# Three tile groups instead of two between projection and routing in a hybrid encoder layer

### What is the reference?

```python
def trunk_layer(x, ...):                        # D_MODEL 1024, 4 heads of 128
    h = rmsnorm(x) * (1 + sc1) + sh1
    qkv_a, z, a, b, q_b, k_b, v_b = split(h @ w_in)
    o_a, conv_new, s_new = gdn_mixer(...)       # causal conv of width 4, gated delta rule: a state S passes from chunk to chunk
    o_b = diff_attn(...)                        # block-causal: tile t sees the keys of tiles 0..t; the sample sees a cache of 1024
    x = x + g1 * (concat(o_a, o_b) @ w_out)
    h2 = rmsnorm(x) * (1 + sc2) + sh2
    x = x + g2 * peer(h2)
    return x, (k_new, v_new, s_new, conv_new)

def peer(xb):                                   # 16384 experts of one neuron, 8 heads x top 16 = 128 experts per row
    sc = (xb @ w_q) against sub_keys            # w_q 1024 x 2048
    gate, eidx = softmax and indices of the top 16 of each head
    act = gelu(einsum('thkd,td->thk', u_tab[eidx], xb))
    return einsum('thk,thkd->td', gate * act, v_tab[eidx])
```

### What was edited?

Three tiles instead of four go through all stages ahead of the gathers. The other six go in two groups of three, each with a Projection, a Delta, an Attention and a Router stage of its own, woven in one after the other. Tiles 3 to 5 hold no sample tile, so those stages get a form without it; their convolution tail and their state S pass to the second group through scratch memory in DRAM. The slot numbers, the steps between pieces of woven work, and the slots whose v rows VectorE weights (`EVERY`) are set for each group. `Group` has the fields t0, t1, stage, project_at, steps, delta_at, apart, attend_at, base, step, behind, pace, route_at, routes in this order.

```diff
-FRONT = 4
+FRONT = 3
...
-HELD = FRONT
+HELD = 4
...
-PROJECT_AT, DELTA_AT, ATTEND_AT, ROUTE_AT = 115, 221, 334, 477
-EVERY = ((PROJECT_AT, DELTA_AT, 4, (0, 1, 2)), (DELTA_AT, ATTEND_AT, 4, (0,)), (ATTEND_AT, NSLOT * FRONT, 3, (0,)))
+FIRST = Group(3, 6, 2, 88, (2.6, 2.2), 167, 14.4, 251, 16, 4.0, 8.9, 0.6, 338, [(3, 338, 384), (4, 365, 413), (5, 394, 442)])
+LATER = Group(6, 9, 3, 443, (2.5, 2.0), 522, 14.4, 606, 18, 5.4, 9.2, 0.6, 724, [(6, 727, 768), (7, 772, 896), (8, 900, 1024)])
+SECOND = LATER.t0
+EVERY = tuple(x for y in (FIRST, LATER) for x in ((y.project_at, y.delta_at, 4, (0, 1, 2)), (y.delta_at, y.attend_at, 4, (0,)), (y.attend_at, y.route_at, 3, (0,))))
...
-        self.V = m.sb("V", [P, NTILES, 512]) if V is None else V
+        self.V = m.sb("V", [P, t1, 512]) if V is None else V
...
-        return self.at(n, off - 5.8) + 3 * self.step
+        return self.at(n, off) + self.behind
...
-    return t >= FRONT or number(t + 1, 0) <= PROJECT_AT
+    return t >= SECOND or number(t + 1, 0) <= FIRST.project_at
...
-    return FRONT <= t < NT
+    return SECOND <= t < NT
...
+        self.halves = 1 if self.cols <= 512 else 2
+        self.half = self.cols // self.halves
...
+                to = [g["pre"][self.t1 * P:self.t1 * P + 3, :]]
...
+            sp.dma_start(g["state"].rearrange("p (h c) -> p h c", h=H), self.S[:, 0, :, :]).then_inc(s["out_done"], 16)
...
-        with ExitStack() as both:
-            late = Apart(nc, both, m)
-            kept = (late.sb("rows_kept", [P, NTILES - FRONT, 3, H, P]), late.sb("z_kept", [P, NTILES - FRONT, H, P]), late.sb("ab_kept", [P, NTILES - FRONT, 8]))
-            stage(PROJECT_AT, lambda m: Projection(nc, g, d, m, FRONT, 15, (3.3, 2.0), kept))
-            stage(DELTA_AT, lambda m: Delta(nc, g, d, m, FRONT, 14, 14.4, kept))
-        stage(ATTEND_AT, lambda m: Attention(nc, g, d, m, FRONT, NTILES, None, None, 16, 4.7, 0.66))
-        steady = range(FRONT, NTILES)
-        stage(0, lambda m: Router(nc, g, d, m, 2, [(t, max(ROUTE_AT + 5, number(t - 1, 4)), number(t, 0)) for t in steady]))
+
+        def group_of(x):
+            n = x.t1 - x.t0
+            with ExitStack() as both:
+                late = Apart(nc, both, m)
+                kept = (late.sb("rows_kept", [P, n, 3, H, P]), late.sb("z_kept", [P, n, H, P]), late.sb("ab_kept", [P, n, 8]))
+                stage(x.project_at, lambda m: Projection(nc, g, d, m, x.t0, x.t1, 15, x.steps, kept))
+                stage(x.delta_at, lambda m: Delta(nc, g, d, m, x.t0, x.t1, 14, x.apart, kept))
+            stage(x.attend_at, lambda m: Attention(nc, g, d, m, x.t0, x.t1, None, None, x.base, x.step, x.behind, x.pace))
+            stage(0, lambda m: Router(nc, g, d, m, x.stage, x.routes))
+
+        for x in (FIRST, LATER):
+            group_of(x)
```

More of the change, by code:

```diff
@@ L3 @@
 from contextlib import ExitStack
+from dataclasses import dataclass
 import numpy as np
@@ L440, in _ @@
             load_x(act, 1)
[L441 to L445, removed]
+            if LAST > 2:
+                with act.Fori(0, LAST - 2) as t:
+                    normalise(t + 1)
+                    load_x(act, t + 2)
+                    evacuate(t)
+                    finish_conv(t)
             normalise(LAST - 1)
@@ L1077 @@
 GRP = 2
-HELD = FRONT
+HELD = 4
 LAG = 4
 ROUTE_FROM, ROUTE_STEP, ROUTE_LONG = 4, 30.5, 52.5
-PROJECT_AT, DELTA_AT, ATTEND_AT, ROUTE_AT = 115, 221, 334, 477
-EVERY = ((PROJECT_AT, DELTA_AT, 4, (0, 1, 2)), (DELTA_AT, ATTEND_AT, 4, (0,)), (ATTEND_AT, NSLOT * FRONT, 3, (0,)))
+@dataclass
+class Group:
+    t0: int
+    t1: int
+    stage: int
+    project_at: float
+    steps: tuple
+    delta_at: float
+    apart: float
+    attend_at: float
+    base: float
+    step: float
+    behind: float
+    pace: float
+    route_at: float
+    routes: list
+FIRST = Group(3, 6, 2, 88, (2.6, 2.2), 167, 14.4, 251, 16, 4.0, 8.9, 0.6, 338, [(3, 338, 384), (4, 365, 413), (5, 394, 442)])
+LATER = Group(6, 9, 3, 443, (2.5, 2.0), 522, 14.4, 606, 18, 5.4, 9.2, 0.6, 724, [(6, 727, 768), (7, 772, 896), (8, 900, 1024)])
+SECOND = LATER.t0
+EVERY = tuple(x for y in (FIRST, LATER) for x in ((y.project_at, y.delta_at, 4, (0, 1, 2)), (y.delta_at, y.attend_at, 4, (0,)), (y.attend_at, y.route_at, 3, (0,))))
 class Between:
@@ L1135, with __init__ @@
     KW = [P * (t + 1) for t in range(NT)] + [PAST + LS]
-    def __init__(self, nc, g, d, m, t0, t1, wout, V, base, step, pace=1.0):
-        self.g, self.d, self.pace = g, d, pace
+    def __init__(self, nc, g, d, m, t0, t1, wout, V, base, step, behind, pace=1.0):
+        self.g, self.d, self.pace, self.behind = g, d, pace, behind
         self.t0, self.t1, self.n = t0, t1, (t1 - t0) * H
         self.wout = m.sb("wout", [P, DC, D]) if wout is None else wout
-        self.V = m.sb("V", [P, NTILES, 512]) if V is None else V
+        self.V = m.sb("V", [P, t1, 512]) if V is None else V
         self.base, self.step = base, step
@@ L2287, with __init__ @@
     BLOCKS, GROUPS, ZED, TAIL, SAMPLE = 12, 3, 3, 4, 8
[L2288 to L2292, removed]
+    def __init__(self, nc, g, d, m, t0, t1, base, steps, kept):
+        self.g, self.d, self.t0, self.t1, self.n = g, d, t0, t1, t1 - t0
+        n, self.sampled = self.n, int(t1 > NT)
+        self.full, self.kinds = n - self.sampled, 1 + self.sampled
+        self.TAPS = self.kinds * (CONV_W - 1) * 12
         self.rows, self.z, self.ab = kept
         self.units = [(b // 4, b) for b in range(self.BLOCKS)] + [(self.ZED, i) for i in range(n)]
-        self.units += [(self.SAMPLE, c) for c in range(3)] + [(self.TAIL, 0)] + [(c, i) for c in (5, 6, 7) for i in range(n)]
+        self.units += [(self.SAMPLE, c) for c in range(3 * self.sampled)] + [(self.TAIL, 0)] + [(c, i) for c in (5, 6, 7) for i in range(n)]
         self.base, self.steps = base, steps
[L2297 to L2300, removed]
+        self.long = self.full * P
+        self.cols = self.long + LS * self.sampled
+        self.halves = 1 if self.cols <= 512 else 2
+        self.half = self.cols // self.halves
+        self.wide = self.cols + self.kinds * (CONV_W - 1)
         self.xt = self.rows[:, :, :, :, :].rearrange("p t j h c -> p t (j h c)")[:, :, 0:D]
@@ L2346, in sync @@
         wv = d["w_in"][0].rearrange("(k p) c -> p k c", p=P)
-        half = self.TAPS // 2
+        half = self.TAPS // self.kinds
         def weights(j):
@@ L2355, in streams @@
             sp.dma_start(self.small[0:half, :], g["pre"][t0 * P:t0 * P + 3, :].rearrange("j (b c) -> (j b) c", c=P)).then_inc(s["small_in"], 16)
-            sp.dma_start(self.small[half:2 * half, :], d["state_conv"][0, 0].rearrange("j (b c) -> (j b) c", c=P)).then_inc(s["small_in"], 16)
-            sp.dma_start(self.small[2 * half:, :], d["conv_w"][0].rearrange("j (b c) -> (j b) c", c=P)).then_inc(s["small_in"], 16)
-            for i in range(n - 1):
+            if self.sampled:
+                sp.dma_start(self.small[half:2 * half, :], d["state_conv"][0, 0].rearrange("j (b c) -> (j b) c", c=P)).then_inc(s["small_in"], 16)
+            sp.dma_start(self.small[self.TAPS:, :], d["conv_w"][0].rearrange("j (b c) -> (j b) c", c=P)).then_inc(s["small_in"], 16)
+            for i in range(self.full):
                 sp.dma_start(self.xt[:, i, :], d["x_prompt"][0, (t0 + i) * P:(t0 + i + 1) * P, :]).then_inc(self.x_in[i], 16)
             weights(0)
-            sp.wait_ge(s["zeroed"], 1)
-            sp.dma_start(self.xt[0:LS, n - 1, :], d["x_sample"][0]).then_inc(self.x_in[n - 1], 16)
+            if self.sampled:
+                sp.wait_ge(s["zeroed"], 1)
+                sp.dma_start(self.xt[0:LS, n - 1, :], d["x_sample"][0]).then_inc(self.x_in[n - 1], 16)
             yield self.at(0, 1)
@@ L2383, in ends @@
             sp.wait_ge(s["ends_sb"], 1)
-            for j, name in enumerate(("new_conv_p", "new_conv_s")):
-                sp.dma_start(d[name][0, 0].rearrange("j (b c) -> (j b) c", c=P), self.ends[j * half:(j + 1) * half, :]).then_inc(s["out_stored"], 16)
+            if self.sampled:
+                to = [d[name][0, 0] for name in ("new_conv_p", "new_conv_s")]
+            else:
+                to = [g["pre"][self.t1 * P:self.t1 * P + 3, :]]
+            for j, rows in enumerate(to):
+                sp.dma_start(rows.rearrange("j (b c) -> (j b) c", c=P), self.ends[j * half:(j + 1) * half, :]).then_inc(s["out_stored"], 16)
         weave(Between(None, 0), streams(), kept(), ends())
@@ L2393, in sync @@
         sp.wait_ge(s["v_rows"], 4)
[L2394 removed]
+        sp.wait_ge(s["out_stored"], 16 * self.kinds)
     def scalar(self, act):
@@ L2464, in convolved @@
                 for b in two:
-                    act.activation(self.cT[:, b % 2, :], self.acc[:, b % 2, 0:long], ACT.Silu)
-                    act.activation(self.cS[:, b, :], self.acc[:, b % 2, 3 + long:3 + long + LS], ACT.Silu).then_inc(s["silu"], 1)
+                    last = act.activation(self.cT[:, b % 2, :], self.acc[:, b % 2, 0:long], ACT.Silu)
```

(26 more changed lines are left out.)

85 lines of the change are left out of this document (49 added, 36 removed).

### What does the profiler show before the change?

The page is one execution under the profiler, slowest core; times in us unless marked ns, Lnnn a source line. Parts: engine busy times, 40 slices in busy tenths (PEclk is TensorE's granted clock), DMA queues, the critical chain, the costliest instruction groups (busy, mean ns, idle before and its releaser), DMA issues.

```text
span 4081.3 us, 37024 instructions
## 1 busy us (share of the span) xinstructions
PE 3216.4 (79%) x11151; PEld 1731.8 (42%) x11151; DVE 2579.3 (63%) x5819; ACT 1050.3 (26%) x2832; POOL 2302.6 (56%) x2217
## 2 busy tenths in 40 slices
PE   7988686689769887985678877597788779769766
PEld 2437453355346434662344435253244235225322
DVE  1327346388869557885677676757656756855754
ACT  2222231122125312332354321211121121121111
POOL 0013000578767567566654575577777777767774
PEclk9989788799979899997899998799999999989998
DMA  9232331999999899889987899899999999999997
GB/s 342 103 138 102 134 139 60 386 326 321 336 347 372 309 344 384 281 310 353 351 285 268 304 346 359 295 409 409 391 403 409 395 403 409 401 396 409 409 355 281
DMA packets 387133, 1303.42 MB, mean 319 GB/s; under 512 B 42757, under 2 KB 47133, under 8 KB 385914
## 3 DMA queue, kind: packets, MB, share of 16 engines
q0 software_dynamic: 308080, 1120.70, 72.2%
q1 hardware_dynamic: 75146, 170.27, 11.3%
q10 hardware_dynamic: 3712, 10.09, 0.7%
HBM read 1270.18 MB, written 35.05 MB: 320 GB/s over the span
## 4 chain that ended last, share of the span: by engine, by line
PE 25%; DMA 19%; DVE 14%; POOL 14%; issue 8%; ACT 3%; SPq 1%; DVEq 0%; ACTq 0%; POOLq 0%
DMA ubuf<-in_peer_u,idx 15%; PE PS L2176 11%; POOL vbuf L2054 7%; POOL ubuf L2051 6%; DVE ubuf L2223 6%; PE PS L2544 3%; PE PS L1820 2%; PE PS L1495 2%; DMA wq<-in_peer_wq 1%; PE PS L2541 1%; PE PS L1431 1%; DMA ubuf<-in_peer_u,idx_s 1%; DVE yacc L2205 1%; PE PS L1467 1%; DMA ckeys<-rest_scratch 1%
## 5 line engine op out<-in xcount | busy, mean ns | idle before, releaser
L2176 PE MATMUL PS<-vbuf,diag 128*128 128x512 f32 x3612 | 1789.5, 636 | 459.1 <-ACT diag L2126 398.1
L2054 POOL DMA_INDIRECT vbuf<-in_peer_v,idx x1024 | 1082.4, 1057 | 678.9 <-PE PS L2176 433.2
L2051 POOL DMA_INDIRECT ubuf<-in_peer_u,idx x1024 | 1084.0, 1059 | 372.9 <-issue 278.7
L2176 PEld LDWEIGHTS PS<-vbuf,diag 128*128 128x128 f32 x3612 | 686.9, 202 | 1309.9 <-issue 722.2
L2223 DVE SCALAR_TENSOR_TENSOR ubuf<-ubuf,PS 128x1024 f32<-128x1024 f32 x544 | 663.5, 1220 | 535.4 <-DMA ubuf<-in_peer_u,idx 474.1
L2223 DVE SCALAR_TENSOR_TENSOR ubuf<-ubuf,h2e 128x1024 f32<-128x1024 f32 x512 | 621.5, 1219 | 268.1 <-DMA ubuf<-in_peer_u,idx 267.5
L2141 ACT ACTIVATE dots<-dots 128x2 f32<-128x2 f32 x528 | 107.1, 203 | 1976.7 <-DVE ubuf L2223 1976.3
L1820 PEld LDWEIGHTS PS<-h2T,wq 128*128 128x128 f32 x2304 | 293.6, 194 | 107.2 <-issue 103.1
L2126 ACT ACTIVATE diag<-ident,dots 128x128 f32<-128x128 f32 x903 | 311.5, 386 | 5.2 <-PE PS L2176 3.9
L1820 PE MATMUL PS<-h2T,wq 128*128 128x128 f32 x2304 | 296.5, 277 | 11.3 <-ACT qhT L1765 7.4
L482 PE MATMUL PS<-w_in_sb,hT 128*128 128x512 f32 (+1 forms) x512 | 202.8, 555 | 3.7 <-DVE hT L507 2.7
(11 more groups left out here) (446 smaller groups left out, 3433.7 us busy)
## 6 DMA issues: line engine op xcount, KB each, us to landing
wq<-in_peer_wq SPq DMA_DIRECT2D x12, 2048.0 KB, 34.2
ubuf<-in_peer_u,idx POOLq DMA_INDIRECT x1024, 7.8
vbuf<-in_peer_v,idx POOLq DMA_INDIRECT x1024, 7.7
w_in_sb<-in_w_in SPq DMA_DIRECT2D x7, 2048.0 KB, 19.9
wst<-in_w_in SPq DMA_DIRECT2D x7, 2048.0 KB, 16.8
wada<-in_w_ada SPq DMA_DIRECT2D x5, 2048.0 KB, 14.9
wq<-in_w_ada SPq DMA_DIRECT2D x5, 2048.0 KB, 9.2
sh<-pre_scratch SPq DMA_DIRECT2D x12, 768.0 KB, 5.6
```

Of the source, the lines that this page charges most:

```text
L2051: pool.indirect_dma_start(out=g["ubuf"][:, c % RU, :], out_offset=None, in_=d["peer_u"][0], in_offset=bass.IndirectOffsetOnAxis(ap=at, axi ...
L2054: pool.indirect_dma_start(out=g["vbuf"][:, c % RV_, :], out_offset=None, in_=d["peer_v"][0], in_offset=bass.IndirectOffsetOnAxis(ap=at, ax ...
L2176: last = pe.matmul(PS[:, h, :], g["diag"][:, (at - 1) % DIAGS, :], g["vbuf"][:, c % RV_, h * 512:(h + 1) * 512], start=(n == 0), stop=(n = ...
```

### How fast was the old version?

| | before |
|---|---|
| time, median of 3 runs (lowest to highest) | 4085.37 us (4085.12 to 4087.63) |
| span of the profiled execution | 4081.3 us |
| TensorE matmul / weight load busy | 3216.4 us (79%) / 1731.8 us (42%) |
| VectorE busy | 2579.3 us (63%) |
| ScalarE busy | 1050.3 us (26%) |
| GpSimd busy | 2302.6 us (56%) |
| DMA moved | 1303.42 MB, of it 1120.70 MB by the gathers' queue |

### What did the forecast say?

TensorE and chains between engines bound the part ahead of the gathers; in the woven stream neither DMA nor TensorE was taken as full. 4085 - 125 (front) + 90 (stream) = 4050 us, range 3980 to 4125 us.

### What happened to the run time?

Run time stayed within half a per cent, up by 0.46%.

| | before | after |
|---|---|---|
| time, median of 6 runs each (lowest to highest) | 4085.24 us (4077.37 to 4091.56) | 4102.04 us (4094.41 to 4103.45) |
| ratio to before, 95% interval | | 1.0046 (1.0030 to 1.0063) |
| span of the profiled execution | 4081.3 us | 4101.0 us |
| first gather issued at | 717.6 us | 596.4 us |
| from there to the end | 3363.7 us | 3504.6 us |

The changed kernel is 0.46% slower. The part ahead of the gathers lost 121.2 us, and the stream behind it grew by 140.9 us.

The account below looks back on a forecast made before the run.

Parts of the forecast that it names:

- what the front part gives back: Ahead of the gathers: one tile of four leaves, making this part about 125 us shorter.
- the net of the stream: In the gather stream: about 90 us really added, out of listed costs of up to 220 us.
- a sixth woven tile: In the gather stream: one more tile woven in costs 86 us, the excess per tile measured over five tiles.
- reloading weights: Second set of stages: w_in, wout and the router's weights load again, 65 us at 403 GB/s if gathers pay for all.
- two stage entries: Second set of stages: two stalls of the gathers repeat, 24 us for cached keys and 48 us for the router's weights.
- a discount: In the stream: more slots per tile and 55 more value rows on VectorE thin out TensorE; 220 us become about 90.
- The rival named in the prediction: In the stream: excess follows slots with woven work, entries stall fully again; some 200 us more, 4160 us; slower at 0.30.
- half of that: The milder form of that slower outcome, called likelier: 4115 us for the kernel; slower at 0.30 overall.

### Why was the prediction wrong?

The prediction was 4050 us, faster; the kernel took 4102 us, 0.46% more than before. The main cause is that two more tiles are routed in few slots, which the forecast had not priced: the routing stages lost 232 us against the steady pace, where they had lost 158. The forecast let the loss per woven tile fall; it rose.

In what follows, a slot is one gather of u rows and one of v rows, the steady pace is the 2.63 us per slot of the kernel before once nothing but routing was woven in, and excess is what a stretch takes beyond that pace.

**Right: what the front part gives back.** The forecast was 125 us for one tile less ahead of the gathers; the first gather came 121.2 us earlier (596.4 instead of 717.6 us). The matmuls of the projection and the output projection gave 67.8 us of it, where 66.5 had been forecast.

**Wrong: the net of the stream.** The forecast took 90 us, from a list that added up to 220 us (86 for a sixth woven tile, 65 for reloading weights, 72 for two stage entries) and a discount, since each tile would get more slots and no resource was full. The stream grew by 140.9 us, more than the front gave back, and that is the outcome. The step that failed is the discount, "the excess per tile should drop". The forecast's 86 us per tile were taken over projection, delta rule, attention and the routing right behind them. Counted so by slots, the excess was 441 us for five tiles before, 88 each, and is 598 us for six, 100 each. Four things were missed or mis-sized.

1. *Routing was counted as part of "a tile", and what it costs depends on the slots it has.* This is the largest part: +74 of the 141 us. The kernel before routed four tiles (1 to 4) in few slots and the others over about 124 slots each, at a small price. The changed kernel must route tiles 3, 4 and 5 between its two groups in 105 slots and tile 6 in 51, so six are squeezed. With three routings of the kernel before squeezed into 46 slots each, and not a byte or an instruction added, it took 73 us more, 24.5 each; two more squeezed ones are 49 us at that price. The other 25 us are not shown in an experiment of their own; the stage's entries, with their loads, lie in the same stretches.
2. *More slots per tile did not lower the excess per tile.* Projection, delta rule and attention alone had 372 us of excess for five tiles and 437 for six: 74 and 73 us per tile, with 72 and 88 slots per tile. Part of what a lighter weave may have saved was eaten by the next two points.
3. *The reload of weights costs less than its bytes.* With seven eighths of the second set's loads (23.9 MB) gone, the changed kernel took 23 us less, not the 59 us of the steady rate: some 26 us for all 27.3 MB, where the forecast listed 65. The 48 us wait for the router's weights does not stand in the chain of waits of the kernel after at all, and the first routing entry has 15.5 us for the routing keys there; the attention entries have 19 and 25 us for their cached keys, where the kernel before had 24 us.
4. *256 slots changed the memory that VectorE's dot products read h2 from.* This was in the diff and not in the forecast. Doing only that in the kernel before cost 29 us.

The chain of waits of the kernel after at the three entries (start us, us, what):

```profile
1472.23 19.38 DMA ckeys<-rest_scratch
...
1760.39 15.46 DMA scr<-in_peer_keys
...
2718.20 24.97 DMA ckeys<-rest_scratch
```

Added as if they were independent, two more squeezed routings (49), the second loads (26) and h2 from SBUF (29) make 104 of the 141 us. That they add is argued, not shown, and the first and third were measured in the kernel before, in surroundings where less was woven. What is left, some 37 us, falls to the sixth tile's own work and to the entries, and is not split further; leaving out half of the projection's products of five tiles (89 us of TensorE) made the kernel before 38 us faster, so TensorE's work is paid for at less than half its time.

*What makes a squeezed routing cost time.* Not the transfers, since the run with squeezed routings added none. Around one squeezed routing, 50 slots grew by 31 us: GpSimd's wait for v buffers, which TensorE gives back, rose from 7.6 to 34.3 us, and its 100 gather instructions took 1.037 instead of 0.955 us each, 8 us. Cutting the query products to an eighth took 44 of the 73 us away and left the gather instructions as long as they were. In the changed kernel, where each of three routings overlaps the next, the two halves can be told apart. Over its slots 365 to 442, cutting TensorE's part lowered the waits from 31.6 to 9.7 us; cutting VectorE's selection left them at 33.6 us but shortened the gather instructions from 1.287 to 1.216 us. The gains of the whole kernel were 11 us, 7 us (within noise), and 35 us for both. So a bunched routing costs in two ways at once, through late v buffers and through longer gather instructions, and relieving one engine leaves the other's share. Why VectorE's routing work lengthens the gathers' instructions is not shown; with the dot products' operands alone moved to SBUF they also grew, from 0.971 to 1.058 us.

The same holds for the stream as a whole. Of its 141 us, GpSimd spent 96.5 us in longer gather instructions and 42.8 us in longer pauses. In slots 512 to 767, steady before and woven now, a gather instruction took 1.132 instead of 0.971 us, 82 us together. This is another cut through the same time and not to be added to the list above.

The rival named in the prediction (excess follows the number of slots) does not hold for the three stages as it was put: per slot their excess fell from 1.03 to 0.82 us. It has a part in it all the same, since woven slots have the longer gather instructions whatever they weave, and 775 slots are now ahead of the steady part where 530 were (1.147 and 1.141 us for a gather instruction in them, 0.97 us behind). The forecast gave 4160 us for that rival and 4115 us as "half of that", which no halving of its numbers gives: half of its 200 us ends at 4060 us, and half way from 4085 to 4160 is 4122. That 4102 us lies in the stated range is luck in part: the list's loads and entries were too high, the squeezed routings and the change of memory were not in it, and the discount was far too large.

### What carries over to other kernels?

When background work is woven into a saturated stream, price it by its deadline: squeezed from 124 slots into 46, the same routing cost 24.5 us more, so moving a fixed amount of work from a prologue into a stream pays only if the pieces that come due between stages are not bunched. Splitting a group in two adds bunched ends, a second load of the weights and slots whose operands lie in other memory; read in the diff which operands move. "No engine is full" in an average is no reason for a discount: take the excess per unit of work as it was measured, until a run shows that it falls. And look at the length of the instructions that issue the stream's transfers, not only at what they wait for: two gather instructions and their gaps had 2.54 us of a 2.64 us slot before, so any lengthening soon sets the pace.

### What did the runs show of the hardware?

GpSimd's indirect gather instructions took longer while VectorE's dot product (1.22 us in either form) had both operands in SBUF: 1.058 against 0.971 us each with h2 in PSUM, over the 512 gathers of 256 slots, and the kernel was 29 us slower. Of the 512, 185 took over 1.0 us, where 20 had; the median was 0.94 us in both. The Trainium skill, "SBUF — State Buffer", section "Who interferes with whom", says that a VectorE instruction with two SBUF inputs contends with a GpSimd instruction that reads SBUF, and that one with at most one SBUF input, outside the 2-port modes, does not; the direction agrees with this run. The section also says that the lock on the shared ports is exclusive and, of VectorE's 2-port modes, that the one that issues second fully blocks. In the run with h2 in SBUF, a block of a whole instruction is not seen where it was looked at: a dot product with both operands in SBUF that began at 3099.32 us, while a gather instruction ran until 3100.03 us, took its usual 1.22 us, and the gather instruction that began at 3100.34 us, 0.20 us before that dot product ended, took 1.02 instead of 0.94 us.

The weights' loads and the gathers ran beside each other at 372 GB/s, and taking most of the loads away left 334 GB/s and nearly the same pace of gathers (276 and 268 us for 79 slots), although the 16 DMA engines had shown as 97% busy. A DMA share near 1 was no sign that bytes set the time: the steady gathers reached 402 to 403 GB/s at a share of 1.02.
